# Moving the probabilities' normalisation to ScalarE, spreading two output tiles over the SSM matmuls, and putting the sample batches ahead of the GELU

## The chip, the cores and the metric

One core of one Trainium2 chip runs one launch of the kernel. The metric is the device time of that launch in microseconds (us), lower is better. It is measured in several runs; one further execution was taken with the hardware profiler.

## The reference

One layer of a hybrid streaming encoder, in float32: 512 prompt tokens and 8 running sample streams of 16 tokens, 640 tokens in all, of width 1024.

```python
z = rmsnorm(x, g_norm_mix) @ w_in                  # q, k, v, u
s = q @ k.T * 64**-0.5                             # 8 heads, chunks of 64, window 128 + own chunk
m = max(max(s), sink)
p = exp(s - m); denom = sum(p) + exp(sink - m)
a = (p / denom) @ v                                # head group A
h = scan(abar * h + bbar @ u)                      # head group B: 32 groups, complex state of 64
y = gelu(Re(C h) + d * u)
y = y * sigmoid(y @ w_glu + b_glu)
x = x + concat(rmsnorm(a), rmsnorm(y)) @ w_out
x = x + hierarchical_moe(rmsnorm(x))               # top-2 of 32 SwiGLU experts
return rmsnorm(x, g_final)                         # and the new k, v and states
```

## The kernel before

The program is written engine by engine (`block.sync`, `gpsimd`, `tensor`, `scalar`, `vector`). Each engine works through its own list from top to bottom; a `wait_ge` on a semaphore holds everything behind it on that engine. No scheduler changes the order.

**Projection.** Ten projections `project(0..9)` (L602, L603) give k, q, v and u.

**Attention loop.** The prompt's scores are done in 8 units (4 blocks of 128 queries, two halves of the heads). A unit n passes through the engines like this: PE `scores(n)` (L688); DVE `masked(n)` adds the mask (L1414), takes the maximum (L1387) and derives the bias (L1393 to L1395); ACT `exps(n)` (L1030, L1033); DVE `unit_out(n)`, by `after_exp`, forms the reciprocal of the sum (L1400, L1401) and multiplies the probabilities by it (L1403); PE `turn_probs(n)` transposes them (L702); ACT `pt_copy(n)` takes them out of PSUM (L1041); PE `weighted` multiplies by v after every second unit (L713); ACT `square_out` squares the result (L1064), PE `squares` sums it (L725) and DVE `attn_out` stores the scaled copy (L1429). The loop over n is written out in each engine's list with the units two apart: iteration n handles `scores(n + 2)`, `masked(n + 2)` and `exps(n + 2)` beside `turn_probs(n)`.

SSM preparation is threaded through the same iterations. DVE builds `out_table(0)` and `out_table(1)` (L1333 to L1335) behind `masked` in iterations 2 and 3, and `streams` in iteration 4. PE transposes a table in iteration 3 (`turn_bp`, L620; copied by ACT, `bp_copy`, L1003), forms chunk sums in iteration 4 (`chunk_sums`, L631; copied by ACT, `sum_copy`, L1009) and the convolution taps in iterations 5 and 6 (`kernels`, L647; copied by ACT, `kern_copy`, L1016).

**From the taps to the experts.** When all taps are copied, POOL adds the skip term (L493, L495) and SP writes the taps into a block-Toeplitz table by 8 DMAs of short rows (L297, semaphore `conv_in`). DVE meanwhile runs `scan` (L1359 to L1382). PE multiplies output tiles 0 and 1 (`out_project`, L739), then waits for `conv_in` and `states_done` and runs `ssm_out` (L660, L664), which ACT copies out (`ssm_copy`, L1024). The result goes through HBM by 8 DMAs and one load (L315, L317) to change its layout, and ACT applies the GELU (L1096). Beside that, the 8 sample streams have their attention in three batches of at most 3 (scores L804, transposes L815, L816, values L828, L829), with output tile 2 in two halves between. The GLU matmuls follow (L844, L846), then the other output tiles, the router, and the experts.

**Experts.** A loop over 32 experts and their tiles of 64 rows; gate and up matmuls are L940 and L941, down is L962. SP loads an expert's weights into one of three buffers when the buffer's last tile is done. The first experts' loads are tied to earlier points of PE's list: expert 0 after `ssm_out` (`y_ps`), experts 1 and 2 after the GLU and the output tiles.

Of the kernel before, what the change touches and what calls it, by code (L numbers as in the profile page):

```python
# [65 lines left out]
def build(nc, a, o):  # L66

    with ExitStack() as ctx:
# [3 lines left out]
        def sem(name):  # L72
# [157 lines left out]
        names = """  # L230
            in_cols in_tables in_small in_x0 in_x1 in_x2 in_x3 in_w_u in_w_qkv in_w_att in_attn in_resid in_rows
# [347 lines left out]
        def _(pe):  # L579
# [56 lines left out]
            def kernels(q):  # L636

                if q >= 1:
                    pe.wait_ge(s["kern_out"], 2 * q)
                for j in range(4):  # L640
                    r = 4 * q + j
                    for table, out in ((ssm_c, slice(P * j, P * j + GC)), (None, slice(P * j + GC, P * j + P))):
                        for i in range(2):
                            for m in range(2):
                                rows = slice(HD * m, HD * m + HD)
                                right = out_tab[rows, r, i, 0:T - 1, :] if table is None else table[rows, i, r, :]
                                ins = pe.matmul(pp[2][0:GC, m, out], bbar[rows, i, r, :], right,  # L647
                                                start=i == 0, stop=i == 1)
                                if j == 3 and table is None and i == 1:
                                    ins.then_inc(s["kern_ps"], 1)  # L650

            def ssm_out(q):

                if q >= 1:
                    pe.wait_ge(s["y_out_done"], 2 * q)
                for j in range(4):
                    r = 4 * q + j
                    out = [pp[2][:, m, NC * j:NC * j + NC] for m in range(2)]
                    for m in range(2):
                        pe.matmul(out[m], conv_w[:, 2 * r + m, :], u_c[:, 2 * r + m, :], start=True, stop=False)  # L660
                    for i in range(2):
                        for m in range(2):
                            rows = slice(HD * m, HD * m + HD)
                            ins = pe.matmul(out[m], out_tab[rows, r, i].rearrange("p t c -> p (t c)"),  # L664
                                            states[rows, r, i, :], start=False, stop=i == 1)
                            if j == 3 and i == 1:
                                ins.then_inc(s["y_ps"], 1)

# [61 lines left out]
            def out_project(t, n):  # L730
# [3 lines left out]
                if n == 0 and t >= 2:  # L734
                    earlier = [u + 1 for u in range(t) if OP_PAIR[u] == OP_PAIR[t]]
                    if earlier:
                        pe.wait_ge(s["op_out"], earlier[-1])
                for k in range(GB):
                    ins = pe.matmul(pp[OP_PAIR[t]][:, n, :], left[:, k, P * i:P * i + P],  # L739
                                    (w_att, w_ssm)[m][:, k, 512 * n:512 * n + 512], start=k == 0, stop=k == GB - 1)  # L740
                if n == 1:
                    ins.then_inc(s["op_ps"], 1)
# [8 lines left out]
            for n in range(8):  # L751
# [5 lines left out]
                elif n == 4:  # L757
# [4 lines left out]
                elif n < 7:  # L762
                    if n == 5:
                        pe.wait_ge(s["out_tab_done"], 1)
                        pe.wait_ge(s["sum_out"], 8)
                    for q in range(2):
                        kernels(2 * (n - 5) + q)
# [16 lines left out]
            for t in range(2):  # L784
                for n in range(2):
                    out_project(t, n)
# [3 lines left out]
            for q in range(4):  # L790
                ssm_out(q)
# [42 lines left out]
            pe.wait_ge(s["gelu_done"], 1)  # L834
# [3 lines left out]
            for n in range(GB):  # L838
# [4 lines left out]
                for k in range(GB):  # L843
                    pe.matmul(pp[n % 2][:, 0, :], w_glu[:, k, P * n:P * n + P], y_g[:, k, 0:512],  # L844
# [130 lines left out]
        def _(act):  # L975
# [93 lines left out]

            exps(0, QPK, unit(0))  # L1070
            exps(1, QPK, unit(1))
            for n in range(8):
# [4 lines left out]
                elif n == 4:  # L1077
                    for h in range(8):
                        sum_copy(h)
                elif 5 <= n < 7:  # L1080
                    for h in range(4):
                        kern_copy(4 * (n - 5) + h)
                pt_copy(n)
                if n + 2 < 8:
                    exps(n + 2, QPK, unit(n + 2))
                if n % 2:
                    square_out(n // 2)
            rs_root(0, stat[:, 1, 0:NT - 1])
# [6 lines left out]
            act.wait_ge(s["y_in"], 16)  # L1095
            act.activation(y_g, y_t, ACT.Gelu_apprx_tanh).then_inc(s["gelu_done"], 1)  # L1096
            pt_copy(9)
            pt_copy(10)
            act.wait_ge(s["av_ps"], NT)
# [69 lines left out]
        def _(dve):  # L1169
# [249 lines left out]
            def unit_out(n):  # L1419
                lo = 0 if n >= 2 else P  # L1420
                pr = soft[n % 3].rearrange("p (h n) -> p h n", h=QPK)
                after_exp(n, QPK, lambda h: pr[:, h, lo:256])
# [58 lines left out]
            for j in range(3):  # L1481
# [5 lines left out]
                before_exp(n, nb, sc, None)  # L1487
                pr = soft[(8 + j) % 3][:, 0:3 * NK].rearrange("p (b n) -> p b n", b=3)
                after_exp(n, nb, lambda b: pr[:, b, :])
# [250 lines left out]
```

## Time and profile before

| | us |
|---|---|
| median of 3 runs | 903.58 (902.35 to 904.64) |
| profiled execution | 899.95 |
| its span in the profile | 897.6 |
| PE busy in the span | 765.5 (85%) |
| DVE busy | 317.4 (35%) |
| ACT busy | 213.8 (24%) |
| POOL busy | 160.2 (18%) |

The profile's times count from the start of the span. In the timeline view a row is a start, a duration from the first to the last of the merged instructions, the engine, the line, the operation, `out<-in`, the shape and a count; a bracket gives the idle time ahead of it and what ended it. A float32 matmul of the program shows as two records. In the windows view each engine has its busy time in the stretch and, in brackets, a count; PEclk is the granted TensorE clock, 1.00 for 2.4 GHz and 0.50 for 1.2 GHz.

### The profile page before, as it was taken

To read this page: it belongs to the slowest core of one execution; us is meant where nothing else is said; L and a number is where in the kernel's file an instruction comes from. 1 tells how busy PE (TensorE), PEld (TensorE's weight loads), DVE (VectorE), ACT (ScalarE), POOL (GpSimd) and SP (SyncE) were. 2 spreads that over 40 slices of the span, in tenths; PEclk is the share of its full clock that TensorE was granted. 3 is DMA by queue.
4 is the path that set the end of the run, shared out by engine and by line. 5 is a ranking of instruction groups with operands and counts; after the bars stand their busy time and mean duration, and the time that the engine had idled before them with its cause. 6 is when DMAs were issued, how large, how long until landed. Compare 5 with 4: busy or idle time off the path is not lost.

```text
span 897.6 us, 15143 instructions
## 1 busy us (share of the span) xinstructions
PE 765.5 (85%) x5066; PEld 492.7 (55%) x5067; DVE 317.4 (35%) x740; ACT 213.8 (24%) x445; POOL 160.2 (18%) x342
## 2 busy tenths in 40 slices
PE   6999968799799992799979779879999999999740
PEld 3555546568454562466646455556666666666430
DVE  3587798840215334222221112112222222222117
ACT  4001235401332221022221121212222222222113
POOL 2015013100002000322221121112222222222100
PEclk9999988985879995799999999899999999999985
DMA  8202070270862449399999999999999959999965
GB/s 355 76 1 108 31 101 28 26 218 2 275 253 84 165 165 392 132 420 416 419 416 420 419 419 419 419 419 419 420 402 377 419 211 371 418 419 416 419 243 248
DMA packets 59592, 255.37 MB, mean 285 GB/s; under 512 B 19850, under 2 KB 22794, under 8 KB 36368
## 3 DMA queue, kind: packets, MB, share of 16 engines
q1 hardware_dynamic: 52560, 242.86, 69.0%
q0 software_dynamic: 6240, 11.46, 3.4%
q10 hardware_dynamic: 768, 0.72, 0.2%
q8 instruction: 16, 0.26, 0.1%
q14 instruction: 8, 0.07, 0.0%
HBM read 241.38 MB, written 22.30 MB: 294 GB/s over the span
## 4 chain that ended last, share of the span: by engine, by line
PE 53%; DMA 17%; SPq 13%; DVE 10%; ACT 3%; issue 3%; POOLq 0%; POOL 0%; DVEq 0%; ACTq 0%
PE pair L940 14%; PE pair L962 9%; DMA slot<-in_w_exp_up 7%; PE pair L739 7%; PE pair L602 5%; SPq L329 4%; DMA reg_f<-in_w_exp_up 4%; SPq L332 4%; SPq L323 3%; PE pair L941 3%; DMA slot<-in_w_in_qkv 2%; PE pair L664 2%; PE pair L660 2%; PE pair L844 2%; PE pair L916 1%
## 5 line engine op out<-in xcount | busy, mean ns | idle before, releaser
L940 PE MATMUL pair<-slot,probs 128*64 128x256 f32 x800 | 184.9, 391 | 20.7 <-DMA slot<-in_w_exp_up 19.6
L941 PE MATMUL pair<-slot,probs 128*64 128x256 f32 x800 | 185.1, 391 | 0.0
L940 PEld LDWEIGHTS pair<-slot,probs 128*64 128x64 f32 x800 | 112.3, 141 | 73.0 <-issue 38.2
L941 PEld LDWEIGHTS pair<-slot,probs 128*64 128x64 f32 x800 | 112.3, 142 | 0.0
L1579 DVE TENSOR_TENSOR sums<-iota_t,sums 128x640 bf16<-128x640 f32 x38 | 32.0, 841 | 221.2 <-POOL sums L534 216.1
L940 PE MATMUL pair<-reg_h,probs 128*64 128x256 f32 x384 | 90.0, 395 | 11.2 <-DMA reg_f<-in_w_exp_up 11.0
L962 PE MATMUL pair<-slot,sums 128*64 128x512 f32 x400 | 91.3, 597 | 4.5 <-ACT sums L1152 4.5
L941 PE MATMUL pair<-reg_f,probs 128*64 128x256 f32 x384 | 90.1, 395 | 0.0
L602 PE MATMUL pair<-reg_h,slot 128*128 128x512 f32 x160 | 82.4, 597 | 2.7 <-DVEq L1241 1.9
L1634 DVE TENSOR_TENSOR probs<-pair,probs 64x256 f32<-64x256 f32 x74 | 31.5, 426 | 136.8 <-ACT probs L1150 91.7
L940 PEld LDWEIGHTS pair<-reg_h,probs 128*64 128x64 f32 x384 | 54.5, 143 | 37.9 <-issue 22.7
L518 POOL DMA_INDIRECT y_scr<-sums,y_now x40 | 42.1, 1052 | 157.1 <-ACT sums L1158 100.7
L1148 ACT ACT_TABLE_LOAD x37 | 47.5, 1283 | 45.8 <-issue 45.7
L510 POOL DMA_INDIRECT probs<-hf_scr,row_u x38 | 40.3, 1060 | 94.8 <-DVE row_u L1588 94.8
L962 PEld LDWEIGHTS pair<-slot,sums 128*64 128x64 f32 x400 | 31.6, 136 | 45.7 <-issue 45.7
L941 PEld LDWEIGHTS pair<-reg_f,probs 128*64 128x64 f32 x384 | 54.4, 143 | 0.0
L1158 ACT COPY sums<-pair 128x512 f32<-128x512 f32 x37 | 21.6, 585 | 135.0 <-PE pair L962 135.0
L603 PEld LDWEIGHTS pair<-reg_h,slot 128*128 128x128 f32 x160 | 30.4, 190 | 38.2 <-issue 38.2
L1150 ACT ACTIVATE probs<-pair 64x256 f32<-64x256 f32 x37 | 14.0, 377 | 113.8 <-PE pair L941 113.8
L739 PE MATMUL pair<-slot,reg_h 128*128 128x512 f32 x80 | 35.7, 595 | 0.0
L739 PE MATMUL pair<-slot,reg_x 128*128 128x512 f32 x80 | 35.3, 594 | 0.0
L540 POOL COPY y_now<-y_next 128x1 uint32<-128x1 uint32 x37 | 6.9, 187 | 153.4 <-DMA y_scr<-sums,y_now 153.4
(363 smaller groups left out, 1037.2 us busy)
## 6 DMA issues: line engine op xcount, KB each, us to landing
slot<-in_w_exp_gate SPq DMA_DIRECT2D x22, 2048.0 KB, 22.0
slot<-in_w_exp_up SPq DMA_DIRECT2D x22, 2048.0 KB, 26.8
slot<-in_w_exp_down SPq DMA_DIRECT2D x44, 1024.0 KB, 24.0
reg_h<-in_w_exp_gate SPq DMA_DIRECT2D x10, 2048.0 KB, 23.9
reg_f<-in_w_exp_up SPq DMA_DIRECT2D x10, 2048.0 KB, 28.7
reg_h<-in_w_exp_down SPq DMA_DIRECT2D x10, 512.0 KB, 21.0
reg_f<-in_w_exp_down SPq DMA_DIRECT2D x10, 512.0 KB, 21.7
probs_t<-in_w_exp_down SPq DMA_DIRECT2D x10, 512.0 KB, 22.2
```

What stands on the lines that cost most here:

```text
L329: sp.dma_start(w[:, h], down_v[e, :, h]).then_inc(down_in[q], 16)
L332: sp.dma_start(down_w[q][k], down_v[e, :, k // 2, k % 2]).then_inc(down_in[q], 16)
L510: pool.indirect_dma_start(xrow, None, hf_scr, bass.IndirectOffsetOnAxis(row_u[:], 0), bounds_check=2 * TOK - 1, oob_is_err=False).then_inc ...
L518: pool.indirect_dma_start(y_scr2, bass.IndirectOffsetOnAxis(y_now[:], 0), y_out, None, bounds_check=4 * TOK + P - 1, oob_is_err=False).the ...
L602: pe.matmul(t[:, 0, :], columns[n][:, k, :], x_t[:, k, 0:SEQ], start=k == 0, stop=k == KD - 1)
L739: ins = pe.matmul(pp[OP_PAIR[t]][:, n, :], left[:, k, P * i:P * i + P], (w_att, w_ssm)[m][:, k, 512 * n:512 * n + 512], start=k == 0, stop ...
L940: pe.matmul(gu[j][0:TT], lhs, gate_w[q][:, h, c, out], start=n == 0, stop=n == KD - 1)
L941: ins = pe.matmul(gu[j][TT:P], lhs, up_w[q][:, h, c, out], start=n == 0, stop=n == KD - 1)
L962: ins = pe.matmul(yp[TT * h:TT * h + TT], hid_t[:, k, :], down_w[q][k][:, 512 * h:512 * h + 512], start=k == 0, stop=k == KH - 1)
L1148: act.activation(act_g[:, 0:256], gu[0], ACT.Silu).then_inc(s["sg_half"], 1)
L1579: tt(sel, iota_t[:].unsqueeze(1).to_broadcast([P, NT, P]), place_of[:, 0].unsqueeze(2).to_broadcast([P, NT, P]), ALU.is_equal)
L1634: tt(hid[:, part], gu[j], act_g[:, part], ALU.mult)\
```

## The change

Five things, in the text of the program:

- `unit_out` on DVE ends with the reciprocal. The multiplication becomes four ACT instructions, `normal(n)` (copy with a per-row scale), placed in ACT's list behind `exps(n + 1)`, that is, in iteration n - 1.
- PE's `chunk_sums` and ACT's `sum_copy` move from iteration 4 to iteration 5.
- PE's `kernels` leave the attention loop; they stand behind it, with the 8 steps of output tile 0 spread through them. `kern_copy` follows the loop in ACT's list.
- The 8 steps of output tile 1 are spread through `ssm_out`.
- The GELU runs in four blocks, each with its own signal, behind the last sample batch's `pt_copy`; DVE takes the batches in the order in 0, in 1, out 0, in 2, out 1, out 2.

```diff
-            def out_project(t, n):
+            def out_step(t, n, k):
...
+                ins = pe.matmul(pp[OP_PAIR[t]][:, n, :], left[:, k, P * i:P * i + P],
+                                (w_att, w_ssm)[m][:, k, 512 * n:512 * n + 512], start=k == 0, stop=k == GB - 1)
...
-                elif n == 4:
+                elif n == 5:
                     pe.wait_ge(s["bp_out"], 8)
                     pe.wait_ge(s["u_in"], 16 * T)
                     for h in range(8):
                         chunk_sums(h)
-                elif n < 7:
...
-                    for q in range(2):
-                        kernels(2 * (n - 5) + q)
...
-            for t in range(2):
-                for n in range(2):
-                    out_project(t, n)
+            pe.wait_ge(s["out_tab_done"], 1)
+            pe.wait_ge(s["sum_out"], 8)
+
+            def some(t, q):
+                return lambda j: out_step(t, q // 2, 2 * (q % 2) + j // 2) if j % 2 else None
+
+            for q in range(4):
+                kernels(q, some(0, q))
             pe.wait_ge(s["conv_in"], 16 * T)
             pe.wait_ge(s["kern_out"], 8)
             pe.wait_ge(s["states_done"], 3)
             for q in range(4):
-                ssm_out(q)
+                ssm_out(q, some(1, q))
...
+            def normal(n):
+                act.wait_ge(s["rd_done"], n + 1)
+                dst = unit(n)
+                for h in range(QPK):
+                    x = dst(h)[0]
+                    ins = act.activation(x, x, ACT.Copy, scale=sm[:, n % 3, 5, h:h + 1])
+                ins.then_inc(s["norm_done"], 1)
+
             exps(0, QPK, unit(0))
             exps(1, QPK, unit(1))
+            normal(0)
...
                 if n + 2 < 8:
                     exps(n + 2, QPK, unit(n + 2))
+                if n + 1 < 8:
+                    normal(n + 1)
                 if n % 2:
                     square_out(n // 2)
+            for h in range(8):
+                kern_copy(h)
...
-            act.wait_ge(s["y_in"], 16)
-            act.activation(y_g, y_t, ACT.Gelu_apprx_tanh).then_inc(s["gelu_done"], 1)
             pt_copy(9)
             pt_copy(10)
+            act.wait_ge(s["y_in"], 16)
+            for b in range(GB):
+                act.activation(y_g[:, b], y_t[:, b], ACT.Gelu_apprx_tanh).then_inc(s["gelu_done"], 1)
...
             def unit_out(n):
-                lo = 0 if n >= 2 else P
-                pr = soft[n % 3].rearrange("p (h n) -> p h n", h=QPK)
-                after_exp(n, QPK, lambda h: pr[:, h, lo:256])
+                dve.wait_ge(s["exp_done"], n + 1)
+                total, es, rd = [sm[:, n % 3, i, 0:QPK] for i in (3, 4, 5)]
+                step(tt(total, total, es, ALU.add))
+                dve.reciprocal(rd, total).then_inc(s["rd_done"], 1)
...
+            stream_in(0)
+            stream_in(1)
+            stream_out(0)
+            stream_in(2)
+            stream_out(1)
+            stream_out(2)
```

The lists below name instructions by the lines of their own program; in the changed one L1037 and L1040 are `exps`, L1082 is `normal`, L1010 `bp_copy`, L1048 `pt_copy`, L1071 `square_out`.

ACT's list before, from the end of iteration 1 to the start of iteration 3:

```order
L1064 ACTIVATE tables<-pair 128x512
L1041 COPY probs_t<-pair 128x2x256
L1041 COPY slot<-pair 128x2x256
L1030 ACTIVATE sm<-sm 128x4
L1033 ACTIVATE probs,sm<-probs,sm 128x256 x4
L1003 COPY slot<-pair 128x512 x8
```

and the same place in the changed list:

```order
L1082 ACTIVATE slot<-slot,sm 128x256 x4
L1071 ACTIVATE tables<-pair 128x512
L1048 COPY probs_t<-pair 128x2x256
L1048 COPY slot<-pair 128x2x256
L1037 ACTIVATE sm<-sm 128x4
L1040 ACTIVATE probs,sm<-probs,sm 128x256 x4
L1082 ACTIVATE probs<-probs,sm 128x256 x4
L1010 COPY slot<-pair 128x512 x8
```

`normal(2)` now stands ahead of the square of block 0, and `normal(3)` between `exps(4)` and the eight `bp_copy`.

DVE's changed list from `masked(4)` (L1432, L1405) through `out_table(0)` (L1351 to L1353) and `unit_out(3)` (L1440, L1441) to `masked(5)`:

```order
L1432 TENSOR_TENSOR probs<-pair,reg_f 128x1024
L1405 TENSOR_REDUCE sm<-probs 128x4
...
L1351 TENSOR_TENSOR reg_h<-tables,pw 128x2048
L1352 TENSOR_TENSOR reg_h<-tables,pw 128x2048
L1353 TENSOR_TENSOR slot<-reg_h 128x16x128
L1440 TENSOR_TENSOR sm<-sm 128x4
L1441 RECIPROCAL sm<-sm 128x4
L1432 TENSOR_TENSOR slot<-pair,reg_f 128x1024
```

The reciprocal for which `normal(3)` waits is still behind `out_table(0)`; only the four multiplications that followed it are gone.

PE's list before, behind the attention loop (`squares(3)`, the two output tiles, the first of `ssm_out`):

```order
L725 MATMUL pair<-ones,tables 128x1 x4
L739 MATMUL pair<-slot,reg_x 128x512 x16
L660 MATMUL pair<-reg_x,slot 128x80 x2
L664 MATMUL pair<-reg_h,slot 128x80 x4
```

and changed, with rows left out that repeat (the taps are L648, output steps L741, `ssm_out` L662 and L666):

```order
L728 MATMUL pair<-ones,tables 128x1 x4
L648 MATMUL pair<-tables,bbar 16x16 x4
L648 MATMUL pair<-slot,bbar 16x112 x4
L648 MATMUL pair<-tables,bbar 16x16 x4
L648 MATMUL pair<-slot,bbar 16x112 x4
L741 MATMUL pair<-slot,reg_x 128x512
...
L741 MATMUL pair<-slot,reg_x 128x512
L662 MATMUL pair<-reg_x,slot 128x80 x2
L666 MATMUL pair<-reg_h,slot 128x80 x4
L662 MATMUL pair<-reg_x,slot 128x80 x2
L666 MATMUL pair<-reg_h,slot 128x80 x4
L741 MATMUL pair<-slot,reg_x 128x512
```

Between the last taps and the first of `ssm_out` PE's list now holds one output step; before, it held the sixteen of two tiles.

## Rows read from the trace of the kernel before

**Rows 1.** The chain that ended last, by engine (the page, part 4).

```profile
PE 53%; DMA 17%; SPq 13%; DVE 10%; ACT 3%; issue 3%; POOLq 0%; POOL 0%; DVEq 0%; ACTq 0%
```

**Rows 2.** Waits of SP's queue: engine, line, releaser: us in total, times, longest.

```profile
SPq L322 <- PE pair L941: 137.3, 16, 29.7
```

**Rows 3.** Windows view: seven stretches from the attention loop to the experts.

```profile
120.00:175.40 55.40, 38.97 (x530) 29.34 (x530) 48.37 (x70) 29.05 (x75) 15.65 (x23) 0.88 0.39 57
175.40:189.10 13.70, 13.70 (x33) 6.06 (x33) 12.77 (x15) 0.44 (x2) 0.00 (x0) 1.00 0.69 127
189.10:193.90 4.80, 4.80 (x49) 4.07 (x47) 2.48 (x2) 0.00 (x0) 0.00 (x0) 1.00 1.03 388
194.70:222.30 27.60, 25.88 (x144) 22.29 (x144) 0.00 (x0) 1.51 (x4) 0.00 (x0) 0.50 0.12 45
222.30:253.30 31.00, 24.29 (x114) 16.00 (x112) 6.28 (x26) 11.22 (x30) 0.00 (x0) 0.78 0.84 289
243.40:253.30 9.90, 9.17 (x44) 6.26 (x44) 0.00 (x0) 0.62 (x2) 0.00 (x0) 0.50 1.01 425
365.70:860.00 494.30, 456.50 (x3425) 299.81 (x3425) 105.11 (x262) 114.29 (x219) 110.73 (x247) 0.97 0.97 395
```

**Rows 4.** Timeline of ACT, attention loop.

```profile
125.24 1.04 ACT L1003 COPY slot<-pair 128x512 f32<-128x512 f32 x2
...
130.98 0.59 ACT L1003 COPY slot<-pair 128x512 f32<-128x512 f32 x1 [0.18 <-PE pair L620]
...
138.22 0.49 ACT L1033 ACTIVATE slot<-slot,sm 128x256 f32<-128x256 f32 x1
138.62 0.19 ACT L1033 ACTIVATION_READ_ACCUMULATOR slot<-slot,sm 128x1 f32 x1
...
142.19 0.42 ACT L1009 COPY sums<-pair 128x320 f32<-128x320 f32 x1 [0.47 <-PE pair L631]
...
147.16 0.42 ACT L1009 COPY sums<-pair 128x320 f32<-128x320 f32 x1 [0.21 <-PE pair L631]
...
163.09 0.57 ACT L1064 ACTIVATE tables<-pair 128x512 f32<-128x512 f32 x1
...
167.27 1.05 ACT L1016 COPY slot<-pair 16x512 f32<-16x512 f32 x2 [2.19 <-PE pair L647]
```

**Rows 5.** Timeline of DVE, attention loop.

```profile
130.40 0.18 DVE L1401 RECIPROCAL sm<-sm 128x4 f32<-128x4 f32 x1
130.62 4.47 DVE L1403 TENSOR_SCALAR probs<-probs,sm 128x256 f32<-128x256 f32 x4
135.01 1.21 DVE L1414 TENSOR_TENSOR slot<-pair,reg_f 128x1024 f32<-128x1024 f32 x1
...
142.50 2.29 DVE L1335 TENSOR_TENSOR slot<-reg_h 128x2048 f32<-128x2048 f32 x1
...
148.25 1.22 DVE L1414 TENSOR_TENSOR probs<-pair,reg_f 128x1024 f32<-128x1024 f32 x1 [1.16 <-PE pair L688]
```

**Rows 6.** Timeline of PE: a score unit, a quarter of the taps, the last transpose, output tiles.

```profile
147.04 1.13 PE L688 MATMUL pair<-k_t,reg_f 64*128 64x256 f32 x8
...
149.92 0.27 PE L647 MATMUL pair<-tables,bbar 64*16 64x16 f32 x8
...
151.48 0.55 PE L647 MATMUL pair<-slot,bbar 64*16 64x112 f32 x8
...
169.52 1.06 PE L702 MATMUL pair<-ident,probs 128*128 128x128 f32 x8 [0.47 <-ACT slot L1041]
...
175.30 13.98 PE L739 MATMUL pair<-slot,reg_x 128*128 128x512 f32 x32
```

**Rows 7.** Timeline of SP's queue: the Toeplitz DMAs, and the first issue behind their landing.

```profile
172.02 13.11 SPq L297 DMA_DIRECT2D slot<-slot  x8
...
186.97 0.37 SPq L305 DMA_DIRECT2D slot<-in_w_out  x1
```

**Rows 8.** Timeline of ACT: the GELU.

```profile
240.30 2.34 ACT L1096 ACTIVATE reg_x<-reg_h 128x2560 f32<-128x2560 f32 x1 [5.26 <-DMA reg_h<-y_scr]
```

More of the change, by code:

```diff
@@ L230, in build @@
         names = """
+            rd_done
             in_cols in_tables in_small in_x0 in_x1 in_x2 in_x3 in_w_u in_w_qkv in_w_att in_attn in_resid in_rows
@@ L634, in chunk_sums, with kernels @@
                 ins.then_inc(s["sum_ps"], 1)
-            def kernels(q):
+            def kernels(q, fill):
                 if q >= 1:
@@ L650, in kernels, with ssm_out @@
                                     ins.then_inc(s["kern_ps"], 1)
-            def ssm_out(q):
+                    fill(j)
+            def ssm_out(q, fill):
                 if q >= 1:
@@ L667, in ssm_out @@
                                 ins.then_inc(s["y_ps"], 1)
+                    fill(j)
             def turn_kv():
@@ L727, in squares @@
                 ins.then_inc(s["ssq_ps"], 1)
-            def out_project(t, n):
+            def out_step(t, n, k):
                 i, m = t % NT, t // NT
                 left = (attn_t, mix_t)[m]
-                if n == 0 and t >= 2:
+                if n == 0 and k == 0:
                     earlier = [u + 1 for u in range(t) if OP_PAIR[u] == OP_PAIR[t]]
@@ L737, in out_project @@
                         pe.wait_ge(s["op_out"], earlier[-1])
+                ins = pe.matmul(pp[OP_PAIR[t]][:, n, :], left[:, k, P * i:P * i + P],
+                                (w_att, w_ssm)[m][:, k, 512 * n:512 * n + 512], start=k == 0, stop=k == GB - 1)
+                if n == 1 and k == GB - 1:
+                    ins.then_inc(s["op_ps"], 1)
+            def out_project(t, n):
                 for k in range(GB):
[L739 to L742, printed above, removed]
+                    out_step(t, n, k)
             pe.wait_ge(s["in_w_qkv"], 16)
@@ L761, in _ @@
                         chunk_sums(h)
-                elif n < 7:
-                    if n == 5:
-                        pe.wait_ge(s["out_tab_done"], 1)
-                        pe.wait_ge(s["sum_out"], 8)
-                    for q in range(2):
-                        kernels(2 * (n - 5) + q)
                 if n + 2 < 8:
@@ L831, in _ @@
             ins.then_inc(s["av_ps"], 1)
-            pe.wait_ge(s["gelu_done"], 1)
             pe.wait_ge(s["out_w"], 32)
@@ L843, in _ @@
                 for k in range(GB):
+                    if n == 0:
+                        pe.wait_ge(s["gelu_done"], k + 1)
                     pe.matmul(pp[n % 2][:, 0, :], w_glu[:, k, P * n:P * n + P], y_g[:, k, 0:512],
@@ L1076, in _ @@
                         bp_copy(h)
-                elif n == 4:
+                elif n == 5:
                     for h in range(8):
                         sum_copy(h)
-                elif 5 <= n < 7:
-                    for h in range(4):
-                        kern_copy(4 * (n - 5) + h)
                 pt_copy(n)
@@ L1480, in _, with stream_in @@
             op_out(1)
-            for j in range(3):
+            def stream_in(j):
                 nb = min(3, NB - 3 * j)
@@ L1487, in _, with stream_out @@
                 before_exp(n, nb, sc, None)
+            def stream_out(j):
                 pr = soft[(8 + j) % 3][:, 0:3 * NK].rearrange("p (b n) -> p b n", b=3)
-                after_exp(n, nb, lambda b: pr[:, b, :])
+                after_exp(8 + j, min(3, NB - 3 * j), lambda b: pr[:, b, :])
+            stream_in(0)
[4 more added lines that the diff above has]
+            stream_out(2)
             attn_out(NT - 1)
```

## The prediction
> **What bounds the kernel now.** I read the chain that ended last first: PE holds 53% of it, DMA 17%, SP's queue 13%, DVE 10%, ACT 3% [rows 1]. Then the windows: the expert stage runs from 365.7 to 860.0 and is a coupled stream of PE (456.5 of 494.3 busy) and weight loads (DMA share 0.97) [rows 3]. Its loads wait for PE: SP stood 137.3 us in 16 waits for the gate and up matmuls [rows 2], and the first experts' loads hang on `ssm_out`, the GLU and the output tiles. So the whole stage moves with the stage ahead of it, and what the change does between 120 and 272 us comes out at the end one for one.
>
> Four readings of that stretch. In the loop, 120.0 to 175.4, PE is busy 39.0 of 55.4 us [rows 3]: units pass from engine to engine, and the order in each engine's list decides. Then PE does two output tiles without a break, 175.4 to 189.1, while POOL and SP build the Toeplitz table beside it: the last copy of taps ends at 167.27 + 1.05 = 168.3 [rows 4], and the load that waits for `conv_in` issues at 186.97 [rows 7]. That is 18.65 us, all hidden under PE. Third, the granted clock: 1.00 in `ssm_out`'s first quarter, 0.50 in the other three, although PE is busy 25.88 of 27.60 there [rows 3]. Last, from the end of `ssm_out` (222.3, called S) to the GLU (253.3) PE needs 31.0 us, busy 24.29 [rows 3]; the GELU at 240.30 [rows 8] stands on ACT ahead of the last two batches' copies, and behind it PE is at 0.50 until 253.3.
>
> **The attention loop.** The taps leave it: a quarter ran from 149.92 to 152.03, 2.1 us, so 8.4 us of PE and two of the waits for copies. The multiplication moves from DVE to ACT. ACT's form is not in the trace. An exp of the same shape spends 0.40 from its start to its accumulator's read [rows 4], and a 128x512 copy 0.52 [rows 4]; I take 4 x 0.40 + 0.1 = 1.7 us a unit, with 1.2 and 2.0 as ends. It takes over at best one expensive place, 4.47 us for four on DVE at 130.62 [rows 5].
>
> What counts is where `normal` waits. `normal(3)` stands between `exps(4)` and the eight `bp_copy`; its reciprocal comes from DVE behind `out_table(0)`, at 130.40 + 0.18 = 130.6 [rows 5], and what DVE saves ahead of that it loses at `attn_out(0)`, now behind `normal(2)` on ACT. So `bp_copy`, which began at 125.24 [rows 4], begins at 130.6 + 1.7 + 0.1 = 132.4. PE's transposes behind it took 125.24 to about 130.9 [rows 4] and end at 138.1; `scores(5)` takes 1.1 [rows 6], and `masked(5)`, which began at 135.01 [rows 5], begins at 139.3.
>
> From there the chain is, on DVE and ACT by turns: `masked(5)` and `out_table(1)`, 135.01 to 144.79 before [rows 5], 9.8 us, to 149.1; reciprocal 0.4 (two instructions like L1401); `normal(4)` 1.7; `square_out(1)` 0.6 [rows 4]; `attn_out(1)` 0.6 (half of L1414's 1.22), to 152.4; `masked(6)` 3.0 (9.8 less three of 2.29), `exps(6)` 2.15 (four of 0.49 and 0.2), `normal(5)` 1.7, to 159.3. Only now come the sum copies, which moved to iteration 5 and stand behind `normal(5)`: 142.19 to 147.58 [rows 4], 5.4 us, to 164.7. `scores(7)` 1.1, `masked(7)` 3.0, `exps(7)` 2.15, `normal(6)` 1.7, square 0.6, `attn_out(2)` 0.6, reciprocal 0.4, `normal(7)` 1.7, to about 176. From the last transposes to the end of the loop, 169.52 to 175.30 [rows 6], 5.8 us: 181.8. Some 20 hand-overs of 0.08 (148.17 to 148.25, [rows 5, 6]) add 1.6. With the rounding **the loop ends at 184 instead of 175.4**, without a tap done. POOL clears a table behind the transposes, now beside `masked(5)`; the 4.47 stood beside it, so 0 to 3 us more; I take 0, since L1414 kept 1.22 at 148.25 [rows 5] with POOL at work. If PE idles into the half clock in the loop, up to 5 more.
>
> **Taps to `ssm_out`.** A quarter of taps is 2.1 and two steps of 13.98 / 16 = 0.87 [rows 6], plus 0.3 where the two copies (1.05) outlast the last step: 4.15. Three of these, then 2.1 + 0.87, then the copies, 1.15: the last copy ends 16.6 after the loop, at 200.6. From there the skip term, the eight DMAs and their landing, 18.65 us, have **no cover left** but one output step: PE's list holds nothing else until `conv_in`, and the scan on DVE (begun near 176) is done by then. `ssm_out` starts at 219.2 instead of 189.1.
>
> **`ssm_out` with output tile 1.** At full clock a quarter took 4.80 [rows 3]: 4 x 4.8 + 8 x 0.87 = 26.2 us, the copies hidden behind the steps. At the half clock it took 25.88 / 3 = 8.6 [rows 3]: 4 x 8.6 + 8 x 1.75 = 48.4. Before, 189.1 to 222.3, it took 33.2. PE arrives from about 18 us of idling, so it starts at 0.50. The nearest rows stand on both sides: alone it stayed at 0.50 throughout, and the output tiles alone ran at 1.00 [rows 3]. I take a clock that rises after some 8 us, 30 us in all: S at 249.2, **26.9 us later** than 222.3.
>
> The Trainium skill, page "TensorE: Matmul & The Clock Gate", Part 1, says that the throttled state is the default and that sustained matmul activity releases it. The trace does not bear that out for PE's busy share alone: 25.88 of 27.60 us busy, at 0.50 all the while [rows 3]. By that rule the mixture would be fast as soon as PE is busy, and it is a rival below.
>
> **After S.** PE's work there is 24.3, of which 9.17 ran at 0.50 [rows 3]; at full clock 24.3 - 4.6 = 19.7. New waits: PE needs `op_out(1)`, which now follows S (1.3, by L1414's 1.22), and the copies of the first and last batch are uncovered (2 x 1.04 and hand-overs, 2.5). The GLU starts at S + 23.5 instead of S + 31.0; the GELU's input lands near S + 18 [rows 8] and is no longer last. The GLU itself ran at 0.93 [rows 3] and would save about 1 at full clock. Of the 8.5 I take **8.0 off**; ends: 0, if the batches are late, and 10. The GELU in blocks costs nothing: PE works on the last batch beside it.
>
> **The sum.** 26.9 - 8.0 = +18.9 on the profiled execution's 899.95, 918.9. The median of the runs is 903.58, 3.6 above it: 922.
>
> **The rivals.**
> 1. *The clock stays down in `ssm_out`*, as it did when alone. 48.4 in place of 30: 18.4 more, 940, and 945 if the loop slows with the clock too. For it: three quarters at 0.50 without a break [rows 3]. Against: the mixture holds a quarter of matmuls like the tiles'. Chance 0.24.
> 2. *The clock rises as soon as PE is busy again.* Behind S it rose after some 3 us: 0.78 over 31.0 us leaves 13.6 at 0.50, of which 9.9 are the stretch before the GLU and about 1 the idling ahead of it [rows 3]. Then 26.2 + 1.5 = 27.7, 2.3 less than taken: 920. Chance 0.18. This is the course by the rule of the Trainium skill's page quoted above.
> 3. *Faster: the loop closes up by the taps that leave it.* 8.4 us and two copies of 1.05 off 175.4 give 165; + 16.6 + 18.65 = 200.2; at full clock S = 226.4, 4.1 later, less 8.0: -3.9, 900. It decides at a loop end of about 169. For it: DVE loses work and PE idles 16 us in the loop. Against: the place of `normal(3)` and of the sum copies in ACT's list. Chance 0.05.
> 4. *The batches gain nothing*, because DVE takes them in a fixed order behind `op_out(1)`: 930. Chance 0.08.
>
> **The numbers.** My own course, 0.42, gives 922. Slower by more than 0.3%, about what a measurement of this kernel can tell from no change, are all but rival 3 and 0.03 for a course that lands between: faster 0.05, same 0.03, slower 0.92. Down, cheap normalisation (5 x 0.5) and a quick clock with 10 off the tail give 914, and small errors of the walk 911; up, rival 1 with a slow loop gives 945. Range 911 to 946.
>
> **What would show it.** Right: `bp_copy` near 132 with ACT idle ahead of it for DVE; the loop's end near 184; PE idle some 18 us ahead of `ssm_out` with SP's L298 in it; the GLU about 24 after S; the expert stage unchanged in length. Wrong: a loop end before 170, or `conv_in` there before PE asks for it.

## The result, and the profile after

The changed kernel takes 939.13 us (median of 4 runs, 935.37 to 941.88) against 902.97 for the kernel before, measured beside it (4 runs, 897.17 to 904.64): a ratio of 1.0417, 95% interval 1.0375 to 1.0459. It is slower, by 36.2 us. The profiled execution took 938.46, its span is 935.7: 38.1 more than the span of before. All times and rows below are of this profiled execution unless another kernel is named.

The page's chain by engine, and SP's longest wait, of the changed kernel:

```profile
PE 56%; DMA 15%; SPq 13%; DVE 8%; ACT 4%; issue 2%; POOL 0%; POOLq 0%; DVEq 0%; ACTq 0%
```

```profile
SPq L323 <- PE pair L948: 137.5, 16, 29.7
```

Nothing new bounds the kernel as a whole [rows 1, 2]; SP waits for the gate and up matmuls as long as before (137.3). The windows view shows where the time went. The columns are the stretch and its length, busy time and count of PE, weight loads, DVE, ACT and POOL, then PEclk, DMA share and GB/s:

```profile
120.00:190.00 70.00, 39.52 (x292) 29.87 (x292) 42.65 (x55) 32.59 (x88) 11.64 (x21) 0.70 0.28 41
190.00:209.90 19.90, 19.66 (x273) 10.42 (x272) 9.25 (x12) 4.16 (x8) 0.00 (x0) 0.86 0.01 2
209.90:227.45 17.55, 0.02 (x1) 0.00 (x1) 0.18 (x1) 1.54 (x3) 2.28 (x2) 0.57 0.61 71
227.45:239.40 11.95, 11.95 (x52) 8.94 (x53) 1.28 (x1) 0.76 (x2) 0.00 (x0) 0.50 0.94 350
239.40:251.30 11.90, 11.90 (x53) 8.78 (x52) 0.00 (x0) 0.76 (x2) 0.00 (x0) 0.50 0.01 3
251.30:259.00 7.70, 7.70 (x53) 5.56 (x52) 0.00 (x0) 0.75 (x2) 0.00 (x0) 0.86 0.01 2
259.00:265.80 6.80, 6.77 (x53) 4.81 (x52) 0.00 (x0) 1.04 (x3) 0.00 (x0) 1.00 0.00 0
265.80:291.00 25.20, 22.12 (x112) 14.08 (x112) 7.55 (x27) 9.85 (x31) 0.00 (x0) 0.87 0.84 273
403.80:898.10 494.30, 457.32 (x3425) 300.44 (x3425) 105.33 (x262) 114.69 (x220) 110.91 (x247) 0.97 0.96 395
```

Read it against [rows 3]. The loop ends at 190.0 instead of 175.4, although the taps have left it: PE is busy for 39.5 us of a stretch that is 14.6 longer. Then 19.9 us of taps with tile 0. Then 17.55 us in which PE does nothing. Then the four quarters of `ssm_out` with tile 1, of equal work: 11.95, 11.90, 7.70 and 6.80 us, at 0.50, 0.50, 0.86 and 1.00. S is 265.8, 43.5 after before's 222.3. The tail gives 5.7 back: the GLU starts at 291.06, S + 25.3, for S + 31.0. The last row is a stretch of the expert stage, 38.1 later than that in [rows 3], with the same busy times. From the first gate matmul (403.84, before 365.72) to the end of the span both kernels take 531.9 us, so the stage passes the 38.1 on whole.

**The loop.** ACT's timeline around `bp_copy`, and DVE's ahead of it, to be held against [rows 4] and [rows 5]:

```profile
132.73 1.70 ACT L1082 ACTIVATE probs<-probs,sm 128x256 f32<-128x256 f32 x4 [5.28 <-DVE sm L1441]
134.34 1.04 ACT L1010 COPY slot<-pair 128x512 f32<-128x512 f32 x2
...
152.18 1.70 ACT L1082 ACTIVATE probs<-probs,sm 128x256 f32<-128x256 f32 x4 [5.07 <-DVE sm L1441]
...
160.19 1.69 ACT L1082 ACTIVATE slot<-slot,sm 128x256 f32<-128x256 f32 x4
161.78 0.40 ACT L1016 COPY sums<-pair 128x320 f32<-128x320 f32 x1
```

```profile
129.99 2.29 DVE L1353 TENSOR_TENSOR slot<-reg_h 128x2048 f32<-128x2048 f32 x1
...
132.51 0.18 DVE L1441 RECIPROCAL sm<-sm 128x4 f32<-128x4 f32 x1
141.83 1.22 DVE L1432 TENSOR_TENSOR slot<-pair,reg_f 128x1024 f32<-128x1024 f32 x1 [9.13 <-PE pair L691]
```

ACT stands idle 5.28 us for a reciprocal that DVE forms behind `out_table(0)`, with eight copies queued behind it that need nothing from DVE. They begin at 134.34 instead of 125.24. PE waits 11.74 us for them where it waited 4.75 before, and DVE then waits 9.13 for the scores behind PE's transposes. PE's timeline in the loop:

```profile
134.95 5.55 PE L621 MATMUL pair<-ident,slot 128*128 128x128 f32 x24 [11.74 <-ACT slot L1010]
...
153.94 1.97 PE L705 MATMUL pair<-ident,probs 128*128 128x128 f32 x8 [7.00 <-ACT probs L1082]
...
162.23 6.37 PE L632 MATMUL pair<-reg_x,slot 128*64 128x80 f32 x96 [2.50 <-ACT sums L1016]
...
180.66 1.97 PE L705 MATMUL pair<-ident,probs 128*128 128x128 f32 x8 [1.81 <-ACT probs L1082]
...
188.17 1.87 PE L728 MATMUL pair<-ones,tables 128*128 128x1 f32 x8 [0.70 <-ACT tables L1071]
```

At the places of the second row and of the last, the kernel before has:

```profile
148.11 1.09 PE L702 MATMUL pair<-ident,probs 128*128 128x128 f32 x8
...
174.38 1.05 PE L725 MATMUL pair<-ones,tables 128*128 128x1 f32 x8 [0.70 <-ACT tables L1064]
```

The same groups of eight, and the one at 180.66 (1.06 in [rows 6]), now take nearly twice as long: after the gaps PE runs them at half the clock.

**The wait without cover.** ACT's last tap copies, POOL's skip term, SP's DMAs with the first issue behind their landing, and PE's first of `ssm_out`:

```profile
208.90 1.05 ACT L1023 COPY slot<-pair 16x512 f32<-16x512 f32 x2 [3.36 <-PE pair L648]
```

```profile
210.03 1.04 POOL L494 TENSOR_TENSOR reg_h<-skip,ident 16x512 f32<-16x512 f32 x1 [31.22 <-ACT slot L1023]
211.15 1.24 POOL L496 TENSOR_TENSOR slot<-slot,reg_h 16x512 f32<-16x512 f32 x1
```

```profile
212.46 13.11 SPq L298 DMA_DIRECT2D slot<-slot  x8
...
227.42 0.37 SPq L306 DMA_DIRECT2D slot<-in_w_out  x1
```

```profile
227.45 1.15 PE L662 MATMUL pair<-reg_x,slot 128*128 128x80 f32 x4 [17.53 <-DMA slot<-slot]
```

SP's eight DMAs span the same 13.11 us as in [rows 7]. What was hidden under two output tiles is now a bracket of 17.53 on PE.

**The tail.** The GELU [rows 8] is out of the way, at 289.09 in four blocks behind the last copies, 1.97 ahead of the GLU:

```profile
287.80 1.28 ACT L1116 ACT_TABLE_LOAD   x1
289.09 2.61 ACT L1116 ACTIVATE reg_x<-reg_h 128x640 f32<-128x640 f32 x4
```

### The profile page after: what moved, and what is told of

The parts are those of the page before. It is cut to its first block, busy times and chain, and to the rows that moved or that the text cites. A ratio compares the mean times of both kernels' runs of the same rounds, so it can differ in the third digit from the quotient of the medians.

```text
span 935.7 us, 15146 instructions
## 1 busy us (share of the span) xinstructions
PE 777.2 (83%) x5066; PEld 496.6 (53%) x5067; DVE 303.7 (32%) x708; ACT 226.4 (24%) x480; POOL 158.7 (17%) x342
## 4 chain that ended last, share of the span: by engine, by line
PE 56%; DMA 15%; SPq 13%; DVE 8%; ACT 4%; issue 2%; POOL 0%; POOLq 0%; DVEq 0%; ACTq 0%
PE pair L947 13%; PE pair L969 9%; PE pair L741 8%; PE pair L603 7%; DMA slot<-in_w_exp_up 7%; SPq L330 4%; DMA reg_f<-in_w_exp_up 4%; SPq L333 4%; SPq L324 3%; PE pair L948 3%; DMA slot<-in_w_in_qkv 2%; PE pair L604 2%; PE pair L851 2%; PE pair L666 1%; PE pair L923 1%
## 5 line engine op out<-in xcount | busy, mean ns | idle before, releaser
L947 PE MATMUL pair<-slot,probs 128*64 128x256 f32 x800 | 185.2, 392 | 20.6 <-DMA slot<-in_w_exp_up 19.5
L741 PE MATMUL pair<-slot,reg_x 128*128 128x512 f32 x80 | 45.0, 689 | 0.0
L1468 DVE SCALAR_TENSOR_TENSOR reg_f<-pair,stat,reg_f 128x1024 f32<-128x1024 f32 x10 | 12.8, 1282 | 79.6 <-PE pair L741 59.7
L741 PE MATMUL pair<-slot,reg_h 128*128 128x512 f32 x80 | 35.7, 595 | 0.0
```

The source lines that it names most:

```text
L947: pe.matmul(gu[j][0:TT], lhs, gate_w[q][:, h, c, out], start=n == 0, stop=n == KD - 1)
```

## The experiments

The theory from the prediction, sharpened by the profile after, has three costs and one gain: (a) the place of `normal` in ACT's list, which holds up copies that do not need it and with them the loop; (b) the table built behind the loop without cover; (c) the clock, which PE's idling sets to 0.50 for `ssm_out`; and the tail's gain. The rivals: ACT's multiplication is dear wherever it stands; the mixture of `ssm_out` with an output tile brings the clock down by itself; the tail gives nothing.

**1. The tail alone.** The kernel before with the order of batches and the GELU's blocks of the change.

```diff
-            act.wait_ge(s["y_in"], 16)
-            act.activation(y_g, y_t, ACT.Gelu_apprx_tanh).then_inc(s["gelu_done"], 1)
             pt_copy(9)
             pt_copy(10)
+            act.wait_ge(s["y_in"], 16)
+            for b in range(GB):
+                act.activation(y_g[:, b], y_t[:, b], ACT.Gelu_apprx_tanh).then_inc(s["gelu_done"], 1)
```

> The kernel before with the last part of the change alone: the batches overlapped on DVE, the GELU in four blocks behind the last batches' copies. If that part is what the changed kernel gets back, the GLU starts 5 to 8 us earlier behind the end of ssm_out than the 31.0 of before, the rest stays, and the time is 0.991 to 0.995 of before. If it only worked because PE had been set back (or the batches gain nothing, DVE taking them in a fixed order), the GLU stays at 31.0 and the ratio within 0.999 to 1.003.

Measured: 0.9969 (0.9931 to 1.0007), less than expected and not to be told from no change. In the trace the GLU does start earlier (247.64 for 253.31), and the first gate matmul at 361.01 for 365.72. Here are the first matmuls behind `ssm_out` and of the GLU:

```profile
220.33 3.25 PE L804 MATMUL pair<-reg_f,bp_buf 128*128 128x144 f32 x12
...
247.64 2.08 PE L845 MATMUL pair<-reg_x,slot 128*128 128x512 f32 x2
```

The GLU starts 27.3 behind S for before's 31.0: 3.7 are the tail's, less than the 5 to 8 expected. The other 2.0 come from an earlier S, because in this execution the clock fell later in `ssm_out` (0.56 on the mean behind its first quarter, before 0.50). From the first gate matmul to the end of the span this execution then spent 539.0 us, before's 531.9; SP's 16 waits for gate and up came to 145.0 us for 137.3. In nine of the thirteen traces of this document that stretch takes 531.4 to 532.2 us, in the other four (`tail_alone`, `warm` and those of runs 5 and 6) 535.5 to 539.0, as much more as the tail can give. With one trace of each kernel it stays open whether the kernel or the single execution decides that. `mix1_warm`, below, sees the tail's gain from another side.

**2. The multiplication alone.** The kernel before with `normal` on ACT in the change's places.

```diff
                     exps(n + 2, QPK, unit(n + 2))
+                if n + 1 < 8:
+                    normal(n + 1)
```

> The kernel before with the multiplication on ACT in the change's places, taps and output tiles left where they were. By the place of normal in ACT's list: bp_copy starts 7 to 9 us after the 125.24 of before, with ACT idle ahead of it for DVE; the loop ends 8 to 12 us after 175.4, the last tap copy moves as far, and so does all behind: ratio 1.009 to 1.013. If the loss of the changed kernel comes from the missing cover and the clock alone, DVE's relief pays for ACT's load and the ratio is 0.997 to 1.003.

Measured: 1.0182 (1.0129 to 1.0235), more than expected. ACT's rows are those of the changed kernel 1.2 us earlier, and the tap copies, still in the loop, now queue as well: the last two begin at 183.73, behind a wait of 2.19 for PE, where before had 167.27. The loop ends at 195.7, 20.3 after before's, where 8 to 12 were expected.

```profile
131.56 1.70 ACT L1076 ACTIVATE probs<-probs,sm 128x256 f32<-128x256 f32 x4 [5.28 <-DVE sm L1435]
133.17 1.04 ACT L1004 COPY slot<-pair 128x512 f32<-128x512 f32 x2
...
183.73 1.05 ACT L1017 COPY slot<-pair 16x512 f32<-16x512 f32 x2 [2.19 <-PE pair L648]
```

**3. The same work, another place.** The changed kernel with `bp_copy`, `sum_copy` and `square_out` ahead of the `normal` that stood before them.

```diff
-                if n + 1 < 8:
-                    normal(n + 1)
                 if n % 2:
                     square_out(n // 2)
+                elif n == 2:
...
+                        bp_copy(h)
+                elif n == 4:
...
+                        sum_copy(h)
+                if n + 1 < 8:
+                    normal(n + 1)
```

> The changed kernel with the eight bp_copy, the eight sum_copy and square_out ahead of the multiplication that stood in front of them; nothing else moves, and ACT has the same work. By the place: bp_copy starts near 127 instead of 134.3, the loop ends 5 to 8 us earlier than 190.0, and the time is 1.033 to 1.037 of before (the changed kernel: 1.042). If it is the cost of the multiplication on ACT, wherever it stands, the loop's end stays within 2 us of 190 and the ratio at 1.040 to 1.044.

Measured: 1.0274 (1.0214 to 1.0333), faster than either side expected. ACT's `bp_copy`, and PE's last group of the loop with the first taps behind it:

```profile
125.21 1.04 ACT L1010 COPY slot<-pair 128x512 f32<-128x512 f32 x2
```

```profile
173.68 1.87 PE L728 MATMUL pair<-ones,tables 128*128 128x1 f32 x8 [0.70 <-ACT tables L1071]
175.48 0.29 PE L648 MATMUL pair<-tables,bbar 64*16 64x16 f32 x8
```

`bp_copy` is back at 125.2 and the loop ends at 175.5 instead of 190.0, with the same four ACT instructions a unit. So the place cost the changed kernel's loop some 14 us. It does not follow that the multiplication is free: this loop has lost the taps and is still hardly shorter than before's; run 7 looks at that.

**4. PE kept at work over the wait.** The changed kernel with 24 matmuls repeated while the table lands.

```diff
+            for n in (0, 1):
+                for j in range(12):
+                    pe.matmul(pp[OP_PAIR[1]][:, n, :], attn_t[:, j % GB, P:2 * P],
+                              w_att[:, j % GB, 512 * n:512 * n + 512], start=j == 0, stop=j == 11)
             pe.wait_ge(s["conv_in"], 16 * T)
```

> The changed kernel with 24 more matmuls on PE while the table lands ahead of ssm_out: they repeat steps of output tile 1 into its own bank, which the mixture then starts afresh, so no value changes. If the idling of 17.5 us is what puts PE at 0.50 in ssm_out, the mixture starts at 1.00 and takes 26 to 28 us instead of 38.3, S comes 10 to 12 us earlier, and the ratio is 1.028 to 1.032. If the mixture's own matmuls put it there, as three quarters of ssm_out alone ran at 0.50 before without idling ahead of them, the clock falls behind the first quarter, the mixture takes 33 to 38 us and the ratio is 1.036 to 1.042. If the added matmuls run past the landing, they delay ssm_out: its start past 229 shows it.

Measured: 1.0322 (1.0269 to 1.0374). Windows of the repeats and of the four quarters of the mixture:

```profile
210.40:230.82 20.42, 20.42 (x48) 8.94 (x48) 0.18 (x1) 1.50 (x3) 2.29 (x2) 1.00 0.66 117
230.82:237.30 6.48, 6.48 (x53) 4.75 (x51) 1.28 (x1) 0.75 (x2) 0.00 (x0) 1.00 0.90 364
237.30:243.80 6.50, 6.50 (x53) 4.86 (x52) 0.00 (x0) 0.71 (x2) 0.00 (x0) 1.00 0.32 112
243.80:250.30 6.50, 6.50 (x53) 4.86 (x52) 0.00 (x0) 0.66 (x3) 0.00 (x0) 1.00 0.00 0
250.30:256.80 6.50, 6.50 (x53) 4.86 (x52) 0.00 (x0) 0.66 (x3) 0.00 (x0) 1.00 0.00 0
```

The mixture takes 26.0 us, at 1.00 throughout, for 38.3 in the changed kernel, with the same instructions. The repeats ran some 3 us past the landing (`ssm_out` starts at 230.82 for 227.45), so S came 9.0 us earlier, not 12. That a kernel gets faster by 24 more matmuls shows that the mixture by itself does not bring the clock down, and that the idling ahead of it cost the changed kernel its clock. How long the clock then stays down is another matter. In run 3, behind the same idling (17.50), the mixture had this:

```profile
212.85:247.60 34.75, 34.75 (x208) 25.70 (x208) 1.28 (x1) 2.82 (x8) 0.00 (x0) 0.72 0.33 122
```

A mean of 0.72 is 19.5 us at 0.50 and the rest at 1.00; in the changed kernel it was 26.

**5. The mixture alone.** The kernel before with tile 1 mixed into `ssm_out`, tile 0 whole ahead of it, nothing else.

```diff
-            for t in range(2):
-                for n in range(2):
-                    out_project(t, n)
+            for n in range(2):
+                out_project(0, n)
...
-                ssm_out(q)
+                ssm_out(q, some(1, q))
```

> The kernel before with output tile 1's steps mixed into ssm_out as in the change; taps, normalisation and tail stay, and tile 0, whole, is the cover for half of the table's building. PE idles some 6.7 us ahead of ssm_out (tile 0 ends near 182.4, the table is there at 189.1). If any idling of that length sets the clock back for long, the mixture takes 30 to 38 us and S comes at 219 to 227 (222.3 before): ratio 0.997 to 1.006. If it is the length of the idling that counts (17.5 us in the changed kernel), the mixture runs at 1.00 and takes 26 us, S near 215, ratio 0.990 to 0.994. If the mixture's own matmuls pulled the clock down, it would take 48 us however PE arrives: 1.017.

No ratio can be given, because its four executions fall apart: one took 899.9 us at a mean clock of 0.922, three took 914.5 to 920.8 at 0.898 to 0.900. One of the three was profiled. PE's rows at tile 0 and at the start of `ssm_out`, and the windows behind them:

```profile
179.97 7.11 PE L739 MATMUL pair<-slot,reg_x 128*128 128x512 f32 x16
...
192.30 1.11 PE L660 MATMUL pair<-reg_x,slot 128*128 128x80 f32 x4 [5.22 <-DVE reg_h L1390]
```

```profile
201.00:213.00 12.00, 12.00 (x54) 8.79 (x53) 0.00 (x0) 0.75 (x2) 0.00 (x0) 0.50 0.17 61
...
225.00:237.00 12.00, 12.00 (x54) 8.78 (x53) 0.00 (x0) 0.75 (x2) 0.00 (x0) 0.50 0.00 0
```

Behind 5.22 us of idling, in which PE waited last for DVE's scan, the mixture ran its whole length at 0.50: from 192.3 to 240.6, 48.3 us, PE never idle. This is the price that rival 1 named (48.4). The short gap was enough to bring the clock down; the 899.9 of one execution, of which there is no trace, suggests that it need not.

**6. The multiplication back on DVE.** The changed kernel without `normal`, `unit_out` as before.

```diff
             def unit_out(n):
-                dve.wait_ge(s["exp_done"], n + 1)
-                total, es, rd = [sm[:, n % 3, i, 0:QPK] for i in (3, 4, 5)]
-                step(tt(total, total, es, ALU.add))
-                dve.reciprocal(rd, total).then_inc(s["rd_done"], 1)
+                lo = 0 if n >= 2 else P
+                pr = soft[n % 3].rearrange("p (h n) -> p h n", h=QPK)
+                after_exp(n, QPK, lambda h: pr[:, h, lo:256])
```

> The changed kernel with the multiplication back on DVE, all else as changed: the table still built behind the loop without cover. If the place in ACT's list is all that the loop lost, the loop ends at 172 to 178 as in norm_late (175.6), the wait ahead of ssm_out stays near 17.5 us, and the ratio is 1.022 to 1.030. If ACT's multiplication also relieves DVE by something, the loop ends later than in norm_late, at 180 or more, ratio 1.032 or more. Below 1.015 the missing cover would not be a cost.

Measured: 1.0243 (1.0174 to 1.0313), as expected and not to be told from run 3 (1.0274). This is the ratio of four executions, 919.66 to 927.18; the fifth, the profiled one, took 943.90. In it PE starts `ssm_out` behind the same wait, and runs all of the mixture at 0.50, some 48 us, as in run 5:

```profile
214.88 1.14 PE L662 MATMUL pair<-reg_x,slot 128*128 128x80 f32 x4 [17.52 <-DMA slot<-slot]
```

```profile
248.00:260.00 12.00, 12.00 (x53) 8.79 (x52) 0.00 (x0) 0.75 (x2) 0.00 (x0) 0.50 0.00 0
```

The loop ends at 178.4. Counted from the end of `squares(0)` it takes 56.0 us, run 3's 54.1 and before's 55.3: without the taps the loop is hardly shorter, or not at all, on whichever engine the multiplication is. What the chunk sums' move by one iteration does to it was not tested by itself. What remains in runs 3 and 6, 2.4 to 2.7%, is for the most part the table without cover and the clock.

**7. The multiplication on ACT in the right places, alone.** The kernel before, `normal` behind every copy that does not wait for it.

```diff
                 if n % 2:
                     square_out(n // 2)
+                copies(n + 1)
+                if n + 1 < 8:
+                    normal(n + 1)
```

> The kernel before with the multiplication on ACT, but behind bp_copy, sum_copy, kern_copy and square_out in ACT's list; taps, tiles and tail as before. If only the place cost (norm_alone: 1.018, loop end 195.8), the loop ends at 172 to 178 (175.4 before) and the ratio is 0.995 to 1.003. If ACT, with 1.7 us more a unit, is too full beside the tap copies, the loop ends past 180 and the ratio is over 1.006.

Measured: 1.0050 (1.0019 to 1.0080), between the two expectations: the place takes 1.3 of norm_alone's 1.8%, and half a per cent stays. The profiled loop ends at 180.3, but it also began late: `squares(0)` ends at 122.6, 2.6 after before's. Before's is the earliest of the thirteen traces, whose loops begin at 120.0 to 125.0 with the multiplication on either engine. So some 2 us of the 4.9 are the multiplication's.

**8 to 11. What is left when costs are taken out one by one.** `mix1_warm_tail` is the kernel before with the tail, the mixture of run 5 and eight repeated matmuls ahead of it. `fit_all` adds `normal` on ACT as in run 7. `late_warm` is the changed kernel with run 3's list and 20 repeats, so that it differs from `fit_all` by the place of the taps and of the chunk sums, behind the loop or in it (and by tile 0's steps, which go with the taps). `mix1_warm` is `mix1_warm_tail` without the tail.

```diff
+            for n in range(2):
+                out_project(0, n)
+            for j in range(8):
+                pe.matmul(pp[OP_PAIR[1]][:, 0, :], attn_t[:, j % GB, P:2 * P],
+                          w_att[:, j % GB, 0:512], start=j == 0, stop=j == 7)
```

> The kernel before with what helped, put together: the change's last part, output tile 1 mixed into ssm_out, and eight repeated matmuls of tile 1 (their sums are started afresh, no value changes) that keep PE at work between tile 0 and the table's landing. By the reading that PE's idling sets the clock of ssm_out, the mixture takes 26 us from 189 (26.0 in warm), S comes near 215.3, 7 us sooner than before, and the tail gives 5 more: ratio 0.985 to 0.990. If the clock falls in the mixture all the same, S is at 222 or later and only the tail's gain is left, 0.994 to 1.000.

> norm_late (the loop as fast as before's, ending at 175.6) and 20 repeated matmuls of tile 1 that keep PE at work while the table lands. Of the change's three suspected costs only one is left, the table built behind the loop. By the theory: loop 0, last tap copy at 195.4, ssm_out at 213, 26 us of mixture to 239 (before 222.3: +16.7), less 5 to 6 of the tail, so +11 and a ratio of 1.010 to 1.014. If the order of the taps cost nothing by itself, it would be near 0.995; at 1.020 or more the clock is not what norm_late (1.027) still lost.

> As late_warm, but with the taps and the chunk sums back in the loop, where they were before, and tile 0 whole behind it with eight repeats, so that the table is built under them. It differs from late_warm by the place of the taps alone. By the theory ssm_out starts as before, some 14 us behind the loop's end, the mixture takes 26, and the ratio is 0.988 to 0.995 (norm_fit, 1.005, less the 12 us by which mix1_warm_tail beat before). If it stays over 1.005, the missing cover was not the cost in late_warm.

> mix1_warm_tail (0.989) without the change's last part: what is left of the gain is the clock's. If each half is worth what the traces show (7 us of S, 5 of the tail), the ratio is 0.992 to 0.996; at 0.990 the tail gives nothing, at 0.998 or more the tail gave all of it.

| from one kernel to the next | us, median | ratio to before | step |
|---|---|---|---|
| `mix1_warm_tail` | 891.74 | 0.9893 (0.9861 to 0.9925) | |
| `fit_all`: + multiplication on ACT, well placed | 898.59 | 0.9957 (0.9917 to 0.9996) | +0.6% |
| `late_warm`: + taps behind the loop | 914.65 | 1.0156 (1.0091 to 1.0220) | +2.0% |
| `norm_late`: + PE idle ahead of `ssm_out` | 925.60 | 1.0274 (1.0214 to 1.0333) | +1.2% |
| the change: + `normal` ahead of the copies | 939.13 | 1.0417 (1.0375 to 1.0459) | +1.4% |

Each step is the difference of two ratios. From the half-widths of their intervals I estimate an uncertainty of 0.5 to 0.9% for each step, so the first and the third are only just clear of noise. `mix1_warm` came to 0.9935 (0.9912 to 0.9957), so the tail is worth some 0.4%, with an uncertainty as large, of the 1.1% by which `mix1_warm_tail` is faster than the kernel before. `fit_all` and `late_warm` came out a little above what was expected (0.9957 for 0.988 to 0.995, 1.0156 for 1.010 to 1.014). Windows of `late_warm` (repeats, mixture) and of `mix1_warm` (repeats, mixture, tail):

```profile
198.30:216.80 18.50, 18.15 (x43) 7.76 (x43) 0.18 (x1) 2.48 (x4) 2.30 (x2) 1.00 0.57 68
216.80:242.80 26.00, 26.00 (x208) 19.41 (x208) 1.28 (x1) 2.72 (x8) 0.00 (x0) 1.00 0.43 162
```

```profile
184.80:191.60 6.80, 6.80 (x17) 3.01 (x16) 5.95 (x10) 0.21 (x1) 0.00 (x0) 1.00 0.74 164
191.60:217.60 26.00, 26.00 (x209) 19.32 (x207) 1.28 (x1) 2.77 (x8) 0.00 (x0) 1.00 0.35 134
217.60:247.50 29.90, 23.70 (x114) 14.57 (x112) 7.56 (x27) 10.72 (x29) 0.00 (x0) 0.84 0.85 289
```

In `mix1_warm` PE goes from tile 0 to the mixture without a gap, and the mixture, eight steps longer than before's `ssm_out`, is done 26.0 us after its start, where `ssm_out` alone took 33.2. With the tail the last row's 29.9 become 25.6, a window of `mix1_warm_tail`:

```profile
220.20:245.80 25.60, 22.49 (x114) 13.81 (x112) 7.57 (x27) 10.17 (x31) 0.00 (x0) 0.88 0.84 273
```

So `mix1_warm_tail` is the fastest version here, by 1.1% and 5.0% against the two kernels: it takes the change's mixture and tail, and leaves the taps and the normalisation where they were.

## Why the prediction was right, and which terms were off

The sign, the places and the kind of each cost were right, and the time lies inside the range. The sizes were not: the sum was 17 us short of the measured median, and on the profiled executions the change cost twice what was forecast (+37.8 for +18.9). Most of that is one thing, PE's granted clock: taken as full in the loop, the taps and the tail, and as back after 8 us in the mixture. The range reached as far as 946 because rival 1 with a slow loop gave 945; the author's own course, 922, did not happen. By its own steps:

- **`bp_copy` at 132.4.** Measured 134.34, with ACT idle for DVE's reciprocal as said. The loop began 1.9 us late in this execution (`squares(0)` ends at 121.93, before at 120.02), which the change doesn't explain; without that the step is exact. `normal` took 1.70 a unit, the value taken, and `masked(5)` 1.22, so the 0 for POOL's clearing beside it holds.
- **The loop's end at 184.** Measured 190.0. 1.9 is the late start; the other 4.1 is for the most part the half clock inside the loop, named as "up to 5 more" and taken as 0: from the last transposes (180.66) to the end the loop takes 9.3 us, 5.8 taken, with the groups at half the clock. It should have been taken: the walk itself put PE's wait for `bp_copy` at some 7 us more, and gaps of that kind were what the loop had more of.
- **Taps, 16.6 us.** Measured 19.9 from the loop's end to the last copy. The first 5.5 us ran at 0.50, the rest at 1.00; the quarters at full clock took 4.41 by the copies' spacing (204.49 to 208.90 in ACT's timeline), 4.15 taken.
- **18.65 us without cover.** Measured 17.5; POOL's two steps took 1.04 and 1.24 us, before 1.36 and 2.11.
- **`ssm_out` with tile 1, 30 us.** This is the term that failed by most: 38.3. The forecast let the clock rise after some 8 us, a value between two rows with no measurement of its own; it rose after 26. Both ends of the bound were met, 26.0 in run 4 and 48.3 in run 5.
- **S at +26.9.** Measured +43.5. 1.9 + 4.1 + 3.3 - 1.1 + 8.3 = 16.5 make up the difference of 16.6.
- **The tail, 8.0 off.** Measured 5.7 (GLU at S + 25.3): PE ran it at 0.87, not at 1.00. The wait for `op_out(1)` was 1.47, 1.3 taken. (The 0.93 that the prediction gives for the GLU is not in [rows 3]; a window from 253.30 to 272.50 of the kernel before has it.)

26.9 - 8.0 = +18.9 was forecast, 43.5 - 5.7 = +37.8 came, and the expert stage passed it on whole (+38.1 at the end of the span), as the first part of the prediction said.

**The rivals.** Rival 1, 940, has the measured time, but only in part its course: the clock stayed down for 26 us, not for the whole mixture, and the loop and the taps made up the rest. The profiled executions of runs 5 and 6 show it whole. Rival 2, the clock rising as soon as PE is busy, fell: PE was busy without a break from 227.45 to 251.3 at 0.50. The Trainium skill, page "TensorE: Matmul & The Clock Gate", Part 1, says that sustained matmul activity releases the throttled state. Run 4 agrees so far as a PE that is kept busy stayed at 1.00; run 5's 48.3 us of busy matmuls at 0.50 do not, and here the measurement decides. Rival 3 (the loop closes up by the taps that leave it) was not absurd: with the list of run 3 the loop ends at 175.5, but not at the 169 from which it decides. Rival 4 fell in the traces, where the GLU starts 3.7 to 5.7 us earlier behind S; in the times the tail's gain, 0.3 to 0.4%, is hardly clear of noise.

What stays open: why the clock came back after 19.5 us of the mixture in run 3, after 26 in the changed kernel, and not at all in the profiled executions of runs 5 and 6. Runs 3 and 6 had the same idling ahead of the mixture (17.50 and 17.52 us) and the same matmuls in it, so neither decides it. No run here does.

## What to carry to other kernels

Before an operation is moved to an engine with time to spare, look at what stands behind its wait in that engine's list: here four instructions, 1.7 us a unit in all, cost 0.5 to 0.6% of the kernel where they held nothing up, and their place another 1.3 to 1.4%, undone by writing the copies first. Work that covers a chain of DMAs may be replaced, but not taken away; when two blocks of matmuls are spread through others, ask what PE does while the next input is still landing. And the matmul engine paid twice for its waiting here, in the wait and at the lower clock behind it, so that a few repeated matmuls in an unavoidable gap were worth more than they took (run 4, and `late_warm` against `norm_late`).

## What the runs showed of the hardware that was not expected

- The same mixture of matmuls took 26.0 us behind a busy PE and 48.3 us behind 5.22 us of idling. Behind 17.5 us of idling it took some 35 (run 3), 38.3 (the changed kernel) and some 48 (run 6). The kernels of runs 5 and 6 scatter as widely between executions: one of run 5's was 14.6 to 20.9 us shorter than the other three, one of run 6's 16.7 to 24.2 longer than the other four.
- `ssm_out` alone fell to 0.50 behind a busy PE, busy 25.88 of 27.60 us [rows 3] with gaps of 0.84 at most; with eight output steps spread through it, and PE busy ahead of it, it held 1.00 (runs 4 and 8 to 11) and was done sooner in spite of the added work.
- The expert stage, of the same instructions, took 531.4 to 532.2 us in nine profiled executions and 535.5 to 539.0 in four; in the longest, that of `tail_alone`, SP's waits for gate and up were 7.7 us longer than before's. A gain of 5 us ahead of it can be lost there in a single execution.
